# The initial states' product with C in three products of high and low parts, split by ScalarE and VectorE in the scan body in front

### Which function is being tuned?

```python
cb = jnp.einsum('bcign,bcjgn->bcgij', cc, bc)
y_diag = jnp.einsum('bcgij,bcgrij,bcjgrp->bcigrp', cb, decay_in, xdt)
...
y_off = jnp.einsum('bcign,bcgrpn,bcigr->bcigrp', cc, s_starts, jnp.exp(acs))
y = (y_diag + y_off).reshape(bsz, length, N_SSD_HEADS, SSD_HEADDIM)
```

### Which lines change?

The float32 product of `y_start` becomes three products of fp32r parts, accumulated in the same bank: high C by high state, high C by low state, low C by high state. The parts are made in the body in front, where the states have been loaded: ScalarE rounds C of the group (128x128) and the states (128x1024) behind its half 13 (`state_hi`), VectorE subtracts behind its half 14 (`state_lo`). `y_start` waits for VectorE's last subtraction instead of the load. The C parts take the place of `H`, the parts of the states lie in tiles 24 to 27 of `Z`. Four semaphores become two with summed counts.

```diff
+        LOWS, SUMS = 2 * (NG - 1) + 8, 2 * (NG - 1) + 4
...
-        H = sb("H", [NH, 4 * P])
+        with nc.sbuf_tensor("H", [NH, 4 * P], F32) as place:
+            H = place
+        C_parts = sb("C_parts", [P, 4, P], F32R)
+        ST_h = Z[:, 1, 24:28, :].rearrange("p (d t) n -> p d (t n)", d=2)
+        ST_l = Z[:, 0, 24:28, :].rearrange("p (d t) n -> p d (t n)", d=2)
...
                 def y_start(q):
 
-                    pe.wait_ge(s_("st_loaded"), (L * NG + q + 1) * DMA)
+                    pe.wait_ge(s_("st_low"), L * NG + q + 1)
...
                     for d in range(2):
-                        mm = fp32(A[:, d, :], BC[:, NG + q, P:256], ST[:, d, :], True)
+                        pe.matmul(A[:, d, :], C_parts[:, 0], ST_h[:, d], start=True, stop=False, skip_group_check=True)
+                        pe.matmul(A[:, d, :], C_parts[:, 0], ST_l[:, d], start=False, stop=False, skip_group_check=True)
+                        mm = pe.matmul(A[:, d, :], C_parts[:, 1], ST_h[:, d], start=False, stop=True, skip_group_check=True)
                     mm.then_inc(s_("yoff_done"), 1)
...
+                def state_hi(q):
+
+                    act.wait_ge(s_("st_loaded"), (L * NG + q + 1) * DMA)
+                    act.wait_ge(s_("conv_silu"), L * 12 + 4)
+                    act.wait_ge(s_("yoff_done"), L * NG + q)
+                    act.activation(C_parts[:, 0], BC[:, NG + q, P:256], F.Copy)
+                    act.activation(ST_h, ST, F.Copy).then_inc(s_("st_high"), 1)
...
-                    act.wait_ge(s_("x_summed"), 2 * (L * (NG - 1) + g - 1) + part + 1)
+                    act.wait_ge(s_("high_added"), L * SUMS + 2 * (g - 1) + part + 1)
...
+                    st[13] = st.get(13, []) + [lambda: state_hi(g)]
                     st[15] = [lambda: silu(g)] + st.get(15, [])
...
-                        act.wait_ge(s_("za_summed"), G + 1)
+                        act.wait_ge(s_("high_added"), L * SUMS + 2 * (NG - 1) + G - 4 * L + 1)
...
+                def state_lo(q):
+
+                    dve.wait_ge(s_("st_high"), L * NG + q + 1)
+                    tt(C_parts[:, 1], BC[:, NG + q, P:256], C_parts[:, 0].bitcast(F32), ALU.subtract)
+                    tt(ST_l, ST, ST_h.bitcast(F32), ALU.subtract).then_inc(s_("st_low"), 1)
...
-                    dve.wait_ge(s_("x_low_copied"), 2 * (L * (NG - 1) + g - 1) + part + 1)
+                    dve.wait_ge(s_("low_copied"), L * LOWS + 2 * (g - 1) + part + 1)
...
+                    st[14] = st.get(14, []) + [lambda: state_lo(g)]
                     halves(base + PH_SSD + g * 2, st)
```

More of the change, by code:

```diff
@@ L1104, in scores @@
                     pe.wait_ge(s_("a_read"), G + ONE)
-                    pe.wait_ge(s_("za_summed"), G + 1)
+                    pe.wait_ge(s_("high_added"), L * SUMS + 2 * (NG - 1) + G - 4 * L + 1)
                     kTg = kT[:, span(g, 1), :, :].rearrange("p g b n -> p (g b n)")
@@ L1440, in copy_low @@
                     banks = A[:, 2:4, :] if part else pair(0)
-                    act.activation(x_low[:, part * 512:(part + 1) * 512].rearrange("p (t n) -> p t n", t=2), banks[:, :, 256:512], F.Copy)                        .then_inc(s_("x_low_copied"), 1)
+                    act.activation(x_low[:, part * 512:(part + 1) * 512].rearrange("p (t n) -> p t n", t=2), banks[:, :, 256:512], F.Copy)                        .then_inc(s_("low_copied"), 1)
                 def center_x(g, part):
@@ L1574, in za_low @@
                     act.activation(zaT[:, part * 512:(part + 1) * 512].rearrange("p (t n) -> p t n", t=2), banks[:, :, 256:512], F.Copy)\
-                        .then_inc(s_("za_low_copied"), 1)
+                        .then_inc(s_("low_copied"), 1)
                 def q_body(g, steps):
@@ L1954, in ssd_steps @@
                     return st
+                def state_lo(q):
+                    dve.wait_ge(s_("st_high"), L * NG + q + 1)
+                    tt(C_parts[:, 1], BC[:, NG + q, P:256], C_parts[:, 0].bitcast(F32), ALU.subtract)
+                    tt(ST_l, ST, ST_h.bitcast(F32), ALU.subtract).then_inc(s_("st_low"), 1)
                 def sum_x(g, part):
-                    dve.wait_ge(s_("x_low_copied"), 2 * (L * (NG - 1) + g - 1) + part + 1)
+                    dve.wait_ge(s_("low_copied"), L * LOWS + 2 * (g - 1) + part + 1)
                     low = x_low[:, part * 512:(part + 1) * 512].rearrange("p (t n) -> p t n", t=2)
                     high = A[:, 2:4, 0:256] if part else PM[:, 0:2, 0:256]
-                    tt(high, high, low, ALU.add).then_inc(s_("x_summed"), 1)
+                    tt(high, high, low, ALU.add).then_inc(s_("high_added"), 1)
                 def conv_x(g, part):
@@ L1966, in conv_x @@
                     dve.wait_ge(s_("conv_center"), L * CENTERS + 5 + 2 * (g - 1) + part + 1)
-                    dve.wait_ge(s_("x_summed"), 2 * (L * (NG - 1) + g - 1) + part + 1)
+                    dve.wait_ge(s_("high_added"), L * SUMS + 2 * (g - 1) + part + 1)
                     for j in (0, 1, 3, 4):
@@ L2109, in za_sum @@
                 def za_sum(g, part):
-                    dve.wait_ge(s_("za_low_copied"), 2 * (L * 4 + g) + part + 1)
+                    dve.wait_ge(s_("low_copied"), L * LOWS + 2 * (NG - 1 + g) + part + 1)
                     banks = A[:, 2:4, :] if part else pair(1)
                     held = zaT[:, part * 512:(part + 1) * 512].rearrange("p (t n) -> p t n", t=2)
-                    tt(held, banks[:, :, 0:256], held, ALU.add).then_inc(s_("za_summed") if part else bank_free[1], 1)
+                    tt(held, banks[:, :, 0:256], held, ALU.add).then_inc(s_("high_added") if part else bank_free[1], 1)
                 def q_body(g, steps):
```

### What does the profiler show before the change?

One profiled execution on the slowest core, in us unless ns is written; L12 is line 12 of the kernel. 1 busy time (PEld: TensorE's weight loads), 2 busy tenths in 40 slices (PEclk: granted clock), 3 DMA queues, 4 the chain that ended last, 5 costly groups with the idle time before them and its releaser, 6 DMA issues.

```text
span 2746.2 us, 36766 instructions
## 1 busy us (share of the span) xinstructions
PE 2697.8 (98%) x14416; PEld 2254.6 (82%) x14416; DVE 1990.4 (72%) x2336; ACT 1502.6 (55%) x2189; POOL 172.1 (6%) x242
## 2 busy tenths in 40 slices
PE   7999999999999999999999999999999999999998
PEld 4898888888877888888879888888888888888886
DVE  3488899887997667688865789889866644655555
ACT  3356887784433455534434677788644444555443
POOL 0000101101000000000110011110110000000000
PEclk9999999999999999999999999999999999999999
DMA  9956666666887755577885566666566754545664
GB/s 403 342 183 211 228 223 209 212 222 234 317 306 264 237 185 196 192 285 263 303 284 176 200 224 218 204 231 218 196 230 231 248 202 156 178 158 189 199 217 169
DMA packets 171053, 627.73 MB, mean 229 GB/s; under 512 B 20516, under 2 KB 22820, under 8 KB 166400
## 3 DMA queue, kind: packets, MB, share of 16 engines
q1 hardware_dynamic: 150336, 557.19, 58.3%
q0 software_dynamic: 10672, 33.30, 4.2%
q10 hardware_dynamic: 9872, 34.89, 3.6%
HBM read 611.37 MB, written 13.93 MB: 228 GB/s over the span
## 4 chain that ended last, share of the span: by engine, by line
PE 84%; DVE 9%; issue 2%; ACT 2%; DMA 2%; SPq 0%; DVEq 0%; POOLq 0%; POOL 0%; ACTq 0%
PE PM L504 17%; PE PM L516 17%; PE PM L505 17%; PE A L535 6%; PE PM L535 6%; PE A L837 6%; PE PM L542 3%; PE A L542 3%; DVE arena L602 3%; DVE w_l L482 2%; PE PM L509 1%; DMA Zt<-in_w_mod 1%; PE PM L520 1%; DVE X L602 1%; PE PM L510 1%
## 5 line engine op out<-in xcount | busy, mean ns | idle before, releaser
L482 DVE TENSOR_TENSOR w_l<-raw,w_h 128x1024 fp32r<-128x1024 f32 (+1 forms) x880 | 1060.4, 1221 | 624.5 <-ACT w_h L477 619.2
L477 ACT ACTIVATE w_h<-raw 128x1024 fp32r<-128x1024 f32 (+1 forms) x880 | 906.7, 1046 | 737.6 <-PE PM L516 526.0
L504 PE MATMUL PM<-w_h,hT 128*128 128x512 f32 x1408 | 563.4, 400 | 2.1 <-issue 2.1
L505 PE MATMUL PM<-w_h,hT 128*128 128x512 f32 x1408 | 549.2, 390 | 0.0
L504 PE MATMUL PM<-w_h,Z 128*128 128x512 f32 x1016 | 399.2, 393 | 0.8 <-issue 0.8
L505 PE MATMUL PM<-w_h,Z 128*128 128x512 f32 x1016 | 395.7, 389 | 0.0
L516 PE MATMUL PM<-w_l,hT 128*128 128x512 f32 x1408 | 377.3, 390 | 0.0
L504 PEld LDWEIGHTS PM<-w_h,hT 128*128 128x128 f32 x1408 | 264.6, 188 | 59.6 <-issue 7.8
L516 PEld LDWEIGHTS PM<-w_l,hT 128*128 128x128 f32 x1408 | 264.3, 188 | 57.0 <-DVE w_l L482 0.4
L505 PEld LDWEIGHTS PM<-w_h,hT 128*128 128x128 f32 x1408 | 264.6, 188 | 55.6 <-issue 3.3
L516 PE MATMUL PM<-w_l,Z 128*128 128x512 f32 x1016 | 272.7, 390 | 3.0 <-DVE w_l L482 2.9
(11 more groups left out here) (223 smaller groups left out, 3011.9 us busy)
## 6 DMA issues: line engine op xcount, KB each, us to landing
raw<-in_w_in SPq DMA_DIRECT2D x608, 512.0 KB, 4.3
raw<-in_w_ps SPq DMA_DIRECT2D x128, 512.0 KB, 4.7
arena<-in_w_mod SPq DMA_DIRECT2D x72, 512.0 KB, 6.4
Zt<-in_w_mod SPq DMA_DIRECT2D x32, 1024.0 KB, 16.7
Zt<-acs_scratch ACTq DMA_DIRECT2D x64, 512.0 KB, 5.1
raw<-in_w_pa SPq DMA_DIRECT2D x64, 512.0 KB, 4.2
raw<-in_w_out SPq DMA_DIRECT2D x64, 512.0 KB, 5.2
Zt<-in_w_mod SPq DMA_DIRECT2D x40, 512.0 KB, 6.7
```

Of the source, the lines that this page charges most:

```text
L477: act.activation(w_h[:, k % RING, :, 0:n], half_raw(k, n), ACT.Copy).then_inc(hi_ready, 1)
L482: dve.tensor_tensor(w_l[:, k % RING, :, 0:n], half_raw(k, n), w_h[:, k % RING, :, 0:n].bitcast(F32), ALU.subtract).then_inc(lo_ready, 1)
L504: pe.matmul(tok_out(s), hi[:, kt, tk], wh, start=kt == 0, stop=False, skip_group_check=True)
L505: pe.matmul(tok_out(s), lo[:, kt, tk], wh, start=False, stop=False, skip_group_check=True)
```

### What were the times without the change?

| what | value |
|---|---|
| median of 3 runs | 2747.01 us (2746.21 to 2747.43) |
| the profiled execution | 2748.1 us |
| its span, from the first to the last instruction | 2746.2 us |
| mean granted TensorE clock | 0.997 of full speed |
| busy: TensorE, VectorE, ScalarE, GpSimd | 2697.8, 1990.4, 1502.6, 172.1 us |
| scan bodies of groups 1 to 7 and the last group's, layer 0 | about 226 to 645 us of the span |
| the same of layer 1 | about 1574 to 1993 us |

### What did the forecast say?

TensorE and an equally long ScalarE-VectorE loop were taken as bounds. VectorE's 1.34 us a body, less TensorE's 0.34 us head start and the lead, gave 6.67 plus 6.63 us, 13.5 with handovers: 2760.5 us, range 2753 to 2766.

### What happened to the run time?

Slower: a run takes 0.53% more time than it did.

The changed kernel takes 2761.28 us (median of 4 runs, 2761.0 to 2761.74) beside 2747.03 us before: 14.25 us slower, ratio 1.0053 with an interval of 1.0042 to 1.0065. The profiled execution took 2761.07 us for a span of 2759.2, 13.0 us more than the one of before.

A forecast was written before the change was run, and what follows sets the result against it.

The forecast's parts named there:

- the sum: Delays at the last `xt_T` of 6.67 and 6.63 us in the two layers, 13.5 us in all with handovers.
- 1.34 us forecast: VectorE's two subtractions behind half 14 lengthen each body by 1.34 us, with bounds of 1.14 and 1.54.
- The first late `squares`: In group 1's body, `state_lo(1)` delays `add_y`, and through it `squares`, by 1.34 - 0.34 = 1.00 us.
- The last: By the last `z_silu` of a layer the delays reach 1.00 + 6 x 1.34 = 9.04 us.
- the lead of 2.37 us: In layer 0's last body, `z_silu` ends 2.37 us before TensorE's `xt_T` transposes start; only delay beyond it reaches TensorE.
- ScalarE's copies are free: ScalarE's two copies, 1.3 us together, fit into its 1.93 us of idling for TensorE behind half 13.
- the saving of TensorE is worthless behind the ring: Shorter `y_start` saves TensorE 0.34 us a call, 5.4 us in all, worth nothing once TensorE waits.
- the ring: ScalarE and VectorE hand work round from `squares` to the next `squares`, 53.125 us a turn, never waiting for TensorE.
- 1.6 to 1.8 us of idle TensorE a turn: From the third body on, TensorE idles this long in front of the `xt_T` transposes or a low product.
- TensorE's own turn: TensorE's time from one body's transposes to the next, taken as 53.108 us, about equal to the ring's.

The follow-up runs named there:

- e2: Kernel before plus ScalarE's two copies alone; no VectorE subtraction, `y_start` stays one float32 product: 2746.64 us, 2746.40 before.
- e1: Changed kernel with the parts made but not used; `y_start` multiplies C and states as one float32 product: 2761.30 us, 2746.40 before.
- e8: Changed kernel with low states made for the forward direction alone, the backward product of high C and low state left out: 2753.45 us, 2746.73 before.
- e3: Changed kernel with `y_start` as the product of high parts alone, without the low products and VectorE's subtractions: 2739.58 us, 2746.40 before.
- e9: e3 with ScalarE's `squares` moved from behind half 0 to behind half 2: 2725.91 us, 2746.58 before.
- e6: Changed kernel with ScalarE's `squares` moved from behind half 0 to behind half 2, `state_lo` left behind half 14: 2741.18 us, 2746.73 before.
- e4: Changed kernel with VectorE's subtractions moved from behind half 14 to behind half 0 of the body that uses them: 2743.60 us, 2746.40 before.
- e5: e4 with the second part of the convolution moved on VectorE from behind half 13 to behind half 14: 2742.28 us, 2746.73 before.
- e7: Kernel before with only ScalarE's `squares` moved from behind half 0 to behind half 2: 2746.81 us, 2746.73 before.

### Why was the prediction right?

The mechanism held, and the sum held term by term. `state_lo`: 1.34 us forecast, 1.33 in the timeline. The first late `squares`: 1.00 us later forecast, 274.77 - 273.88 = 0.89 measured. The last: 9.04 forecast, 8.94 measured; the lead of 2.37 us taken off, 6.67 against 6.71 us at the last transposes of layer 0. In layer 1 the way from the first to the last transposes grew from 370.86 to 377.96 us, 7.10; less the 0.34 that the first, shorter `y_start` gave ahead of it, 6.76 against 6.63 (layer 0, reckoned in the same way, gives 6.83). The claim that ScalarE's copies are free (e2), that the saving of TensorE is worthless behind the ring (e1), that VectorE's time is the whole loss (e1 against e2, e8) and that the ring was a bound of its own before (e3, e9) were each shown by a run.

Three points were off. I expected 1.6 to 1.8 us of idle TensorE a turn in one place; the matmul rows show 0.86 + 0.42 = 1.28 in two places. The turn of 54.48 us less the 52.69 of a turn without waits (e6) leaves 1.79, so the rest is counted as busy in the matmul rows. The weight loads in front of them idle for longer (225 to 600 us; total, times, longest):

```profile
PEld PM L521 <- DVE w_l L487: 7.1, 6, 1.3
...
PEld PM L839 <- issue: 4.1, 5, 0.8
```

Second, I priced only the lead in front of `xt_T`. There is a smaller one at half 14, 0.85 us in the body of group 7. It didn't change the sum, because with the subtractions behind half 14 `z_silu` is the later gate of the two, but it cost e4 half its gain.

Third, the 53.108 us that I read as TensorE's own turn are a mean of unlike turns. From one row of `xt_T` to the next are 53.03 us five times and 53.48 the sixth time, in the body behind the last group. So the ring with its 53.125 us was already the longer of the two by 0.09 us a turn, and the lead was not 2.37 us everywhere. In the kernel before, the body of group 7 shows:

```profile
543.02 1.01 ACT L1362 ACTIVATE X<-PM 128x1024 f32<-128x1024 f32 x1
...
546.05 1.04 PE L834 MATMUL PM<-cst,X 128*128 128x128 f32 x8
```

Here it is 546.05 - 544.03 = 2.02 us. The sum was taken at the last transposes, where 2.37 is right, so this didn't touch it; e5 met the smaller lead.

The medians moved by 14.25 us, the two profiled executions by 13.0. The difference lies between the layers, and in the execution of before: from the last transposes of layer 0 to the first of layer 1 it took 1576.64 - 599.53 = 977.11 us, while e2 and e7, where TensorE does the same work on that way, took 975.32 and 975.87. What differs between these executions is open.

### What carries over to other kernels?

Before you move work from a full engine to two that look half empty, follow one turn of the loop on those two: start at a wait of the one for the other and go on until you are back at it. If no wait for the full engine lies on that way, it is a second bound, and its length, not the engines' shares, says what room there is. Then a piece of work costs by where it stands on that way: the same 1.34 us a body cost 14.7 us in all between half 14 and `add_y`, and left the ring's turn at 53.13 us where VectorE waits 1.60 us inside it (e4). With two bounds of nearly equal length, each change has to be tried together with the one that shortens the other.

### What did the runs show of the hardware?

Little that the rows of before had not shown already. The six fp32r products of 512 columns, three to a bank, took 1.40 us, 0.23 us each. VectorE's added pair took 1.33 us, where 1.34 was priced, and ScalarE's 1.15 us, where 1.3 was priced.
